# Sample convolution moved from GpSimd to VectorE, and one channel block of the prompt convolution moved the other way

## The chip, the cores and the metric

The kernel runs on one core of a Trainium2 chip. The metric is device time in microseconds (us), from one launch; lower is better. The engines are named as in the profile: PE is TensorE's matmul, PEld its weight load, DVE is VectorE, ACT is ScalarE, POOL is GpSimd, SP is SyncE, which here only starts transfers.

## The reference, cut to what matters

One step of a hybrid decoder layer for a prompt of 1024 tokens and for 8 sampled sequences of 4 tokens each. All data are float32.

- Mixer: a norm, then one input projection whose columns give queries, keys and values for stick-breaking attention (8 heads of 64) and the two halves of a GLU of 512 channels. The GLU rows enter a causal depthwise convolution of width 31.
- After it come a mixture of 16 experts and the gated residuals.

The convolution is the part that this case is about:

```python
def conv_module(glu_ext, w, b, ln_g, ln_b):
    y = lax.conv_general_dilated(glu_ext, w[:, None, :], (1,), 'VALID', ..., feature_group_count=CONV_CH) + b
    return jax.nn.silu(layernorm(y, ln_g, ln_b))

glu_ext = jnp.pad(glu, ((0, 0), (CONV_WIDTH - 1, 0), (0, 0)))        # prompt: 1024 tokens
glu_ext = jnp.concatenate([state_conv[l], glu], axis=1)              # samples: 8 x (30 + 4) rows
```

So each output column of a channel is a sum of 31 products and a bias: for 1024 prompt tokens, and for 32 sample tokens.

## The kernel before

Channels lie on the 128 partitions, in `NCH` = 4 blocks. `glu_x` (part of `low`) holds the padded prompt GLU, `glu_s` the sample GLU with its 30 old rows, `cw` the 31 weights, the bias and two more vectors of each channel, as one column each. The result goes into `cvT`, 1024 + 32 columns in each block. A tap of a block is one instruction on VectorE, `scalar_tensor_tensor`: out = x * weight + out, with the weight read from a column of `cw`; tap 0 is a `tensor_scalar` that brings in the bias.

The program is written by hand, one instruction list for each engine, with semaphores between them. `join(eng, n)` is a barrier: an engine drains, raises `phase` by one and waits until all five have raised it. Barriers 1, 2 and 3 part four stages:

1. Projection (up to 389 us): PE multiplies, ACT and DVE norm and evacuate, and DVE computes the convolution of the first 768 prompt tokens between its other work (`conv_taps`, L1614). At the end the sample tile goes through the same steps: DVE scales the sample queries and keys (L1680) and adds the last modulation row (`late_rows`, L1583); POOL multiplies by the norm weights (L714); PE turns; ACT writes the sample GLU into `glu_s` (L884) and raises `glu_sb` for the last time, to `NT` = 9; SP stores the results and waits for the stores (L554), then joins.
2. Attention (389 to 656 us), 16 cycles of two units each. DVE first clears some buffers (L1691 to L1695), copies the sample queries into a block-diagonal form (`q_bd`, 8 copies, L1699) and raises `qbd_done`, for which ACT waits before it starts its first sigmoid (L942). Then in each cycle DVE scans (L1711), multiplies (L1719), evacuates, and at the cycle's end does two taps of the convolution of the last 256 prompt tokens (`conv_tap`, L1772 and L1775): 4 blocks, so 8 instructions. In odd cycles a sample sequence's scan (L1740) and product (L1743) come first. In this stage POOL has one thing to do: the sample convolution, all four blocks at once, 128 columns: a multiplication into `cv_tmp` (L726) and an addition to `cvT` (L728) for each tap, 62 instructions with the first product (L724) and the bias (L730). Then POOL waits at barrier 2.
3. Layer norm of the convolution, output projection, residual and routing.
4. The experts: 20 passes, PE with weights streamed in.

`c` is a counter of an engine's own instructions: `c.put` makes one raise it, `c.wait(back=k)` waits until all but the last k are complete.

Of the kernel before, what the change touches and what calls it, by code (L numbers as in the profile page):

```python
# [8 lines left out]
ALU = mybir.AluOpType  # L9
# [3 lines left out]
P = 128  # L13
# [25 lines left out]
def decoder_step(nc, x_prompt, x_sample, cache_k, cache_v, state_conv, page_table, c_prompt, c_sample,  # L39
# [5 lines left out]
    SEQ, D = x_prompt.shape[1:]  # L45
    DB, DS = x_sample.shape[:2]
# [5 lines left out]
    CW, CC = conv_w.shape[1:]  # L52
    TAIL = CW - 1
    E, _, F = w_gate.shape[1:]
    EG = 4
    EPG = E // EG
    KD = D // P
    NTP = SEQ // P
    NT = NTP + 1
    TOK = SEQ + NS  # L60
    NPAIR = H // 2
    NCH = CC // P
# [39 lines left out]
    with ctx:  # L102
        def sb(name, shape, dt=F32):
            return ctx.enter_context(nc.sbuf_tensor(name, shape, dt))

        def sem(name):
            return ctx.enter_context(nc.semaphore(name))


        big = sb("big", [P, 24576])  # L110
        mid = sb("mid", [P, 8192])
        low = sb("low", [P, 9400])
        cvT = sb("cvT", [P, NCH, TOK])
# [11 lines left out]
        cw = sb("cw", [P, NCH, 36])  # L125
# [58 lines left out]
        glu_x = low[:, 0:NCH * GX].rearrange("p (c n) -> p c n", c=NCH)  # L184
        SX = TAIL + DS
        G0 = NCH * GX
        glu_s = low[:, G0:G0 + NCH * DB * SX].rearrange("p (c b n) -> p c b n", c=NCH, b=DB)
# [20 lines left out]
        O0 = 24576 - NPAIR * TOK  # L208
# [4 lines left out]
        S0 = 17416  # L213
# [3 lines left out]
        o_all = big[:, S0 + 912:S0 + 912 + AW]  # L217
        left_row = big[0:1, S0 + 1424:S0 + 1424 + P]
        left = big[:, S0 + 1552:S0 + 1553]
        cv_tmp = big[:, S0 + 1560:S0 + 1560 + P]  # L220
        assert S0 + 1560 + P <= O0
        v_new = xt[0:DS, 1, 0:AW]
        q_bd = xt[:, 0, :].rearrange("p (b c n) -> p b c n", b=DB, c=NPAIR)
        strip_sum = sb("strip_sum", [P, NS])
# [15 lines left out]
        def small(*shape):  # L240
# [7 lines left out]
            if len(shape) == 3:  # L248
# [51 lines left out]
        S = {n: sem(n) for n in names}  # L300
# [8 lines left out]
                   "eq_ready": ("s_left", DB), "part_ready": ("s_keep", 2 * DB), "hot_ready": ("s_at_sb", DB),  # L309
                   "row32_ready": ("s_o_all", DB), "slots_done": ("s_o_ps", DB)}  # L310
        S |= {n: S[m] for n, (m, _) in routing.items()}

        MM_ALL = NCHUNK * NTP + 1
        counted = {"hT_sb": 2 * NT, "mm_chunk": MM_ALL, "post_ps": 3 * NT}
        N0 = {n: counted.get(m, NT) for n, m in zip(third, first, strict=True)}
        N0 |= {n: n0 for n, (_, n0) in routing.items()}
        ada_in = [sem(f"ada_in{i}") for i in range(NEARLY)]
        late_in = [sem(f"late_in{i}") for i in range(NLBUF)]
# [36 lines left out]
        def join(eng, n):  # L355

            eng.drain().then_inc(phase, 1)
            eng.wait_ge(phase, ENGINES * n)
# [299 lines left out]
        def _(pool):  # L658
            c = Chain(pool, S["pool_c"])
# [55 lines left out]
                        .then_inc(S["qk_done"], 1)  # L715
            join(pool, 1)

            y_smp = cvT[:, :, SEQ:TOK].rearrange("p c (b n) -> p c b n", b=DB)
            t_smp = cv_tmp.rearrange("p (c b n) -> p c b n", c=NCH, b=DB)

            def per_channel(k):
                return cw[:, :, k:k + 1].unsqueeze(3).broadcast_to([P, NCH, DB, DS])

            c.put(pool.tensor_tensor(y_smp, glu_s[:, :, :, 0:DS], per_channel(0), ALU.mult))  # L724
            for tap in range(1, CW):
                c.put(pool.tensor_tensor(t_smp, glu_s[:, :, :, tap:tap + DS], per_channel(tap), ALU.mult))  # L726
                c.wait()
                c.put(pool.tensor_tensor(y_smp, y_smp, t_smp, ALU.add))  # L728
                c.wait()
            pool.tensor_tensor(y_smp, y_smp, per_channel(CW), ALU.add)  # L730
            join(pool, 2)

            for t in range(NT):
                pool.wait_ge(S["x1_tmp"], N0["x1_tmp"] + t + 1)
                pool.wait_ge(x_in[t % 2], 16 * ((NT + 1 - t % 2) // 2 + t // 2 + 1))
                n = P if t < NTP else NS
# [812 lines left out]
        def _(dve):  # L1549
            c = Chain(dve, S["dve_c"])  # L1550
            V = nc.vector
# [26 lines left out]
            def late_rows(w):  # L1578
                dve.wait_ge(S["late_used"], KD * (w - 1))
                dve.wait_ge(brow_in[w % 2], 16 * (w // 2) + 16)  # L1580
                if w >= 4:
                    dve.wait_ge(rows_stored[w % 2], 16)
                V.tensor_tensor(mrow[:, w % 2, :], bank[:, 2, 0:AC], brow[:, w % 2, :], ALU.add)\  # L1583
                    .then_inc(S["late_rows"], 1)
# [39 lines left out]
            for t in range(NTP):  # L1624
# [57 lines left out]
                            st[:, 32:36].unsqueeze(2).broadcast_to([P, 4, HD]), ALU.mult)\  # L1682
                .then_inc(S["qk_scaled"], 1)
            late_rows(NADA - 1)
            c.wait()
            join(dve, 1)

# [12 lines left out]
                                    qTs[pp, h // 2, :].rearrange("p (b n) -> p b n", b=DB)))  # L1700
            c.wait()
            dve.sem_inc(S["qbd_done"], 1)
            c.reset()

            def scan(u):
# [60 lines left out]
            def conv_tap(tap):  # L1766

                n0 = SEQ - 2 * P
                for ch in range(NCH):
                    out, x = cvT[:, ch, n0:SEQ], glu_x[:, ch, n0 + tap:SEQ + tap]  # L1770
                    if tap == 0:
                        c.put(V.tensor_scalar(out, x, cw[:, ch, 0:1], cw[:, ch, CW:CW + 1], ALU.mult, ALU.add))  # L1772
                    else:
                        c.wait(back=NCH - 1)
                        c.put(V.scalar_tensor_tensor(out, x, cw[:, ch, tap:tap + 1], out, ALU.mult, ALU.add))  # L1775

            for cy in range(CYCLES):
                u, b = 2 * cy, cy // 2
                if cy % 2 == 1:
                    stick_s(b)  # L1780
                scan(u)
                if cy >= 1:
                    evac_o(u - 2)
                if cy % 2 == 1:
                    evac_a_s(b)
                elif cy >= 2:
                    evac_o_s(b - 1)
                weigh(u)
                for n in PAGES[cy][1:2]:
                    evac_page(n)  # L1790
                scan(u + 1)
                weigh(u + 1)
                if cy >= 1:
                    evac_o(u - 1, b if cy % 2 == 1 else None)
                for n in PAGES[cy][3:4]:
                    evac_page(n)
                for tap in range(2 * cy, min(2 * cy + 2, CW)):
                    conv_tap(tap)
                for n in PAGES[cy][5::2]:
                    evac_page(n)  # L1800
# [65 lines left out]
            for t in range(NT):  # L1866
                s = t % 2
                n, kind = (P, 0) if t < NTP else (NS, 1)
# [287 lines left out]
```

## Time and profile before

| | before |
|---|---|
| median of 3 runs | 1373.02 us (1371.73 to 1373.78) |
| profiled execution | 1372.16 us |
| its span | 1370.4 us |
| PE busy | 1206.0 us, 88% |
| DVE busy | 607.4 us, 44% |
| ACT busy | 317.7 us, 23% |
| POOL busy | 256.4 us, 19% |
| mean granted TensorE clock | 0.947 |

The span runs from the first to the last instruction; the execution's own time is 1.8 us longer. A busy share is an average over four stages with different limits, so each stage is read by itself: by its chain of waits and by its instructions in order of time.

### The profile page before, as it was taken

Reading aid. Unit: us, or ns where it says so; the run is one execution under the profiler, and the core shown is the slowest. Engines: PE = TensorE matmul, PEld = TensorE weight load, DVE = VectorE, ACT = ScalarE, POOL = GpSimd, SP = SyncE. Lnnn points to the kernel's source line nnn. Section 1 sums busy time; section 2 is a strip of 40 time slices with the busy share of each in tenths; the row PEclk is TensorE's granted clock in tenths of the full one; section 3 lists DMA queues with packets and bytes.
Section 4 is the critical chain, followed back from the end, with each engine's and each line's share of the span. In section 5 each row is a group of like instructions: output and inputs, shape, how many; then the busy total and the mean of one; then the engine's idle time right before and its main releaser. Section 6 shows DMA issues by size and latency. Waiting matters only on the chain.

```text
span 1370.4 us, 17798 instructions
## 1 busy us (share of the span) xinstructions
PE 1206.0 (88%) x6137; PEld 558.9 (41%) x6137; DVE 607.4 (44%) x1134; ACT 317.7 (23%) x581; POOL 256.4 (19%) x301
## 2 busy tenths in 40 slices
PE   4899999999948888888898995449999999999995
PEld 2344444444425556555444453213333333333331
DVE  0000777777857988889444224501221212121211
ACT  2121222212135666666213021100000000001000
POOL 1011110111166000000011111201322232323232
PEclk9899999999969999999999997589999999999999
DMA  7933233322174555441622311899768887886653
GB/s 277 394 97 111 82 93 112 111 85 88 51 251 126 148 181 168 129 124 63 226 80 71 102 59 39 299 394 345 289 243 295 325 312 245 310 307 239 223 205 121
DMA packets 119545, 254.15 MB, mean 185 GB/s; under 512 B 16896, under 2 KB 30976, under 8 KB 119481
## 3 DMA queue, kind: packets, MB, share of 16 engines
q1 hardware_dynamic: 97937, 209.33, 44.5%
q0 software_dynamic: 17568, 39.35, 8.3%
q10 hardware_dynamic: 3984, 4.72, 1.0%
q8 instruction: 35, 0.57, 0.2%
q14 instruction: 21, 0.17, 0.0%
HBM read 392.29 MB, written 39.22 MB: 315 GB/s over the span
## 4 chain that ended last, share of the span: by engine, by line
PE 64%; DVE 10%; issue 7%; DMA 7%; SPq 5%; ACT 4%; POOL 1%; PEldq 0%; DVEq 0%; ACTq 0%; POOLq 0%; PEld 0%; another core or an unknown queue 0%
PE bank L1480 19%; PE bank L1221 17%; PE bank L1494 9%; PE bank L1383 5%; DMA big<-in_w_up_dram 2%; PE bank L1253 2%; DVE big L1711 2%; DMA big<-in_w_gate_dram 2%; PE bank L1269 2%; DMA xt<-in_x_prompt_dram 2%; SPq L472 2%; PE bank L1471 1%; ACT big L948 1%; DVE big L1719 1%; ACT big L942 1%
## 5 line engine op out<-in xcount | busy, mean ns | idle before, releaser
L1480 PE MATMUL bank<-big,mid 128*64 128x512 f32 x1280 | 291.1, 602 | 23.5 <-DMA big<-in_w_gate_dram 15.7
L1221 PE MATMUL bank<-big 128*128 128x512 f32 x640 | 285.4, 600 | 4.7 <-ACT big L847 3.8
L1221 PEld LDWEIGHTS bank<-big 128*128 128x128 f32 x640 | 119.4, 191 | 155.3 <-issue 151.2
L1480 PEld LDWEIGHTS bank<-big,mid 128*64 128x64 f32 x1280 | 90.3, 138 | 193.9 <-issue 191.1
L1614 DVE SCALAR_TENSOR_TENSOR cvT<-low,cw,cvT 128x256 f32<-128x256 f32 x360 | 156.6, 512 | 0.0
L1494 PE MATMUL bank<-big,mid 128*64 128x512 f32 x640 | 140.8, 592 | 0.8 <-ACT mid L1082 0.8
L1711 DVE TENSOR_TENSOR_SCAN big<-big 128x1024 f32<-128x1024 f32 (+7 forms) x64 | 84.4, 1359 | 26.1 <-ACT big L942 26.1
L2083 DVE TENSOR_TENSOR xt<-xt,bank 128x512 f32<-128x512 f32 x20 | 13.8, 688 | 165.5 <-ACT xt L1070 158.2
L704 POOL TENSOR_TENSOR st<-st,mhalf 128x16 f32<-128x16 f32 x9 | 27.1, 3012 | 311.2 <-DVE st L1642 299.0
L1494 PEld LDWEIGHTS bank<-big,mid 128*64 128x64 f32 x640 | 46.2, 137 | 91.7 <-issue 90.7
L2104 DVE TENSOR_TENSOR mid<-bank,low 128x512 f32<-128x512 f32 x40 | 25.8, 687 | 127.8 <-PE bank L1494 94.4
L737 POOL TENSOR_TENSOR low<-low,xt 128x1024 f32<-128x1024 f32 (+1 forms) x9 | 21.3, 2371 | 301.5 <-DVE low L1862 301.5
L1383 PE MATMUL bank<-mid,cvT 128*128 128x512 f32 (+1 forms) x144 | 65.9, 613 | 7.0 <-DVE cvT L1836 7.0
L1383 PE MATMUL bank<-mid,big 128*128 128x512 f32 (+1 forms) x144 | 63.3, 593 | 0.0
L1065 ACT ACTIVATE mid<-bank 128x512 f32<-128x512 f32 x20 | 12.0, 598 | 216.2 <-PE bank L1471 216.2
L778 POOL DMA_INDIRECT out_dram<-mid,o_col x20 | 20.1, 1006 | 216.5 <-DVE mid L2106 216.5
L1253 PE MATMUL bank<-big 64*128 64x512 f32 (+3 forms) x192 | 41.7, 541 | 21.3 <-ACT big L948 14.2
L1269 PE MATMUL bank<-identf,big 128*128 128x128 f32 x288 | 45.4, 301 | 7.9 <-ACT big L959 5.7
L1082 ACT ACTIVATE mid<-bank 128x512 f32<-128x512 f32 x20 | 11.9, 597 | 170.4 <-PE bank L1487 163.3
L942 ACT ACTIVATE big<-bank,nbb 128x1024 f32<-128x1024 f32 (+7 forms) x64 | 44.1, 744 | 29.3 <-PE bank L1257 29.2
L1775 DVE SCALAR_TENSOR_TENSOR cvT<-low,cw,cvT 128x256 f32<-128x256 f32 x120 | 50.8, 490 | 0.0
L959 ACT ACTIVATE big<-bank 128x512 f32<-128x512 f32 (+3 forms) x96 | 42.8, 496 | 28.2 <-PE bank L1269 28.1
(293 smaller groups left out, 1332.1 us busy)
## 6 DMA issues: line engine op xcount, KB each, us to landing
big<-in_w_gate_dram SPq DMA_DIRECT2D x42, 2048.0 KB
big<-in_w_up_dram SPq DMA_DIRECT2D x40, 2048.0 KB
big<-in_w_down_dram SPq DMA_DIRECT2D x40, 2048.0 KB
low<-in_w_ada_dram SPq DMA_DIRECT2D x32, 512.0 KB, 3.8
low<-in_cache_v_dram SPq DMA_DIRECT2D x64, 256.0 KB
big<-in_w_in_dram SPq DMA_DIRECT2D x5, 2048.0 KB, 19.7
mid<-in_w_ada_dram SPq DMA_DIRECT2D x16, 512.0 KB, 8.6
xt<-in_x_prompt_dram SPq DMA_DIRECT2D x16, 512.0 KB, 4.8
```

The costliest lines, as they stand in the source:

```text
L472: sp.dma_start(w_in_sb[:, :, cc * 512:(cc + 1) * 512], w_in[0, :, cc * 512:(cc + 1) * 512].rearrange("(k p) n -> p k n", p=P))\
L942: nc.scalar.activation(keep[w][h][:, WIDE[w] - K:WIDE[w]], flat[:, 1024 * h:1024 * h + K], ACT.Sigmoid, scale=-(HD ** -0.5), bias=nbb[:, 2 ...
L959: nc.scalar.activation(aT[u % 2][h][:, b0 * P:b1 * P], bank[:, 4 + (n - 1) % 2, 0:(b1 - b0) * P], ACT.Copy).then_inc(S["at_sb"], 1)
L1221: mm = pe.matmul(bank[:, 4 if cc == 2 else cc, :], hT[:, s, k, :], w_in_sb[:, k, cc * 512:(cc + 1) * 512], start=(k == 0), stop=(k == KD - 1))
L1253: pe.matmul(bank[:, 2 * h + c0 // 512, 0:n], stage[64 * h:64 * h + 64, s, 0, qb * P:(qb + 1) * P], stage[64 * h:64 * h + 64, s, 1, c0:c0 + ...
L1269: mm = pe.transpose(bank[:, 4 + (n - 1) % 2, (kb - b0) * P:(kb - b0 + 1) * P], sig[u % 2][h][:, kb * P:(kb + 1) * P], identf[:, :])
L1383: mm = pe.matmul(bank[0:n, 2 * (t % 2) + cc, :], cat[:, k % NPAIR, t * P:t * P + n], w_out_sb[:, k, cc * 512:(cc + 1) * 512], start=(k == ...
L1480: mm = pe.matmul(bank[half, 2 * s + w, :], xgT[:, s, k, half], w_sb[:, x, k, :], start=(k == 0), stop=(k == KD - 1))
L1494: mm = pe.matmul(bank[half, 6 + w, :], actT[:, s, k, half], wd_sb[:, x, k, w * 512:(w + 1) * 512], start=(k == 0), stop=(k == KF - 1))
L1614: c.put(V.scalar_tensor_tensor(out, src, cw[:, ch, tap:tap + 1], out, ALU.mult, ALU.add))
L1711: V.tensor_tensor_scan(kept, kept, kept, 1.0, ALU.mult, ALU.bypass).then_inc(S["scan_done"], 1)
L1775: c.put(V.scalar_tensor_tensor(out, x, cw[:, ch, tap:tap + 1], out, ALU.mult, ALU.add))
```

## The change

The sample convolution leaves POOL and goes to DVE, as one instruction of 32 columns for each tap and block: 31 x 4 = 124 instructions. Taps 0 to 17 (72 instructions) come after DVE's last instruction ahead of barrier 1, behind a new wait for ACT's last write of `glu_s`; taps 18 to 30 (52 instructions) come behind `qbd_done`, ahead of the first scan. In exchange, DVE's `conv_tap` covers three blocks instead of four, and POOL computes the fourth block of the last 256 prompt tokens: again a multiplication and an addition for each tap, 62 instructions in all, now of 256 columns instead of 128. POOL's tile `cv_tmp` grows to 256 columns.

```diff
-        cv_tmp = big[:, S0 + 1560:S0 + 1560 + P]
+        cv_tmp = big[:, S0 + 1560:S0 + 1560 + 2 * P]
...
             join(pool, 1)
 
-            y_smp = cvT[:, :, SEQ:TOK].rearrange("p c (b n) -> p c b n", b=DB)
-            t_smp = cv_tmp.rearrange("p (c b n) -> p c b n", c=NCH, b=DB)
-
-            def per_channel(k):
-                return cw[:, :, k:k + 1].unsqueeze(3).broadcast_to([P, NCH, DB, DS])
-
-            c.put(pool.tensor_tensor(y_smp, glu_s[:, :, :, 0:DS], per_channel(0), ALU.mult))
+            n0 = SEQ - 2 * P
+            own, last = cvT[:, NCH - 1, n0:SEQ], NCH - 1
+
+            def weight(k):
+                return cw[:, last, k:k + 1].broadcast_to([P, 2 * P])
+
+            c.put(pool.tensor_tensor(own, glu_x[:, last, n0:SEQ], weight(0), ALU.mult))
             for tap in range(1, CW):
-                c.put(pool.tensor_tensor(t_smp, glu_s[:, :, :, tap:tap + DS], per_channel(tap), ALU.mult))
+                c.put(pool.tensor_tensor(cv_tmp, glu_x[:, last, n0 + tap:SEQ + tap], weight(tap), ALU.mult))
                 c.wait()
-                c.put(pool.tensor_tensor(y_smp, y_smp, t_smp, ALU.add))
+                c.put(pool.tensor_tensor(own, own, cv_tmp, ALU.add))
                 c.wait()
-            pool.tensor_tensor(y_smp, y_smp, per_channel(CW), ALU.add)
+            c.put(pool.tensor_tensor(own, own, weight(CW), ALU.add))
+            c.wait()
             join(pool, 2)
...
             late_rows(NADA - 1)
+
+            def sample_taps(t0, t1):
+
+                for tap in range(t0, t1):
+                    for ch in range(NCH):
+                        out = cvT[:, ch, SEQ:TOK].rearrange("p (b n) -> p b n", b=DB)
+                        x = glu_s[:, ch, :, tap:tap + DS]
+                        if tap == 0:
+                            c.put(V.tensor_scalar(out, x, cw[:, ch, 0:1], cw[:, ch, CW:CW + 1], ALU.mult, ALU.add))
+                        else:
+                            c.wait(back=NCH - 1)
+                            c.put(V.scalar_tensor_tensor(out, x, cw[:, ch, tap:tap + 1], out, ALU.mult, ALU.add))
+
+            dve.wait_ge(S["glu_sb"], NT)
+            sample_taps(0, 18)
             c.wait()
             join(dve, 1)
...
             dve.sem_inc(S["qbd_done"], 1)
+            sample_taps(18, CW)
             c.reset()
...
             def conv_tap(tap):
 
                 n0 = SEQ - 2 * P
-                for ch in range(NCH):
+                for ch in range(NCH - 1):
                     out, x = cvT[:, ch, n0:SEQ], glu_x[:, ch, n0 + tap:SEQ + tap]
                     if tap == 0:
                         c.put(V.tensor_scalar(out, x, cw[:, ch, 0:1], cw[:, ch, CW:CW + 1], ALU.mult, ALU.add))
                     else:
-                        c.wait(back=NCH - 1)
+                        c.wait(back=NCH - 2)
                         c.put(V.scalar_tensor_tensor(out, x, cw[:, ch, tap:tap + 1], out, ALU.mult, ALU.add))
```

## Rows read from the trace of the kernel before

**Rows 1.** Page, part 2: DVE's busy tenths in 40 equal slices of the span.

```profile
DVE  0000777777857988889444224501221212121211
```

**Rows 2.** Chain of waits, 380 to 470 us: start us, us, what.

```profile
386.05 3.30 DMA g_d<-mods
...
393.04 0.03 DVEq L1702
...
395.75 2.49 DVE big L1711 x2
...
406.01 1.92 DVE cvT L1772 x4
...
410.31 0.61 DVE mid L1734
```

**Rows 3.** Timeline around barrier 1: start us, us, instruction, idle before it.

```profile
381.06 0.41 DVE L1583 TENSOR_TENSOR mods<-bank,mods 128x256 f32<-128x256 f32 x1
...
382.72 0.28 ACT L884 ACTIVATE low<-bank 128x128 f32<-128x128 f32 x1 [7.44 <-PE bank L1153]
...
389.50 0.08 DVE L1691 MEMSET big<- 128x1 f32 x4 [8.03 <-SPq L357]
```

**Rows 4.** Chain of waits, 434 to 656 us, its shares by line.

```profile
by line: issue 15.9%; PE bank L1253 10.7%; PE bank L1269 9.8%; ACT big L948 9.0%; DVE big L1711 8.5%; DVE big L1719 6.8%; ACT big L942 6.7%; PE bank L1308 6.0%; PE bank L1328 5.8%; PE bank L1295 4.0%; PE bank L1330 3.1%; ACT big L959 2.7%; 
```

**Rows 5.** DVE's waits, 434 to 656 us: in total, times, longest us.

```profile
DVE big L1711 <- ACT big L942: 22.5, 14, 3.8
```

**Rows 6.** Timeline of DVE: convolution taps of 256 columns.

```profile
428.87 4.48 DVE L1775 SCALAR_TENSOR_TENSOR cvT<-low,cw,cvT 128x256 f32<-128x256 f32 x8
...
446.24 0.87 DVE L1775 SCALAR_TENSOR_TENSOR cvT<-low,cw,cvT 128x256 f32<-128x256 f32 x2
...
446.24 3.25 DVE L1775 SCALAR_TENSOR_TENSOR cvT<-low,cw,cvT 128x256 f32<-128x256 f32 x8
```

**Rows 7.** DVE's groups by line and shape: busy us, mean ns.

```profile
L1824 DVE TENSOR_TENSOR cvT<-cvT,big 128x2048 f32<-128x2048 f32 x2 | 4.6, 2293 | 0.1
...
L1824 DVE TENSOR_TENSOR cvT<-cvT,big 128x128 f32<-128x128 f32 x1 | 0.3, 293 | 0.0
```

**Rows 8.** Timeline of DVE, routing: short instructions in a row.

```profile
857.87 0.23 DVE L1964 TENSOR_SCALAR mid<-ramp,mid 128x24 f32<-128x24 f32 x1
858.02 0.44 DVE L1967 TENSOR_REDUCE mid<-mid 128x18 f32<-128x288 f32 x1
...
858.87 0.15 DVE L1978 TENSOR_SCALAR mid<-mid 128x1 f32<-128x1 f32 x1
858.93 0.17 DVE L1980 CAST mid<-pass_i 128x18 f32<-128x18 int32 x1
```

**Rows 9.** Chain of waits, 390 to 392 us: first three of eight copies into q_bd.

```profile
390.85 0.17 DVE xt L1699
...
391.05 0.31 DVE xt L1699
...
391.39 0.17 DVE xt L1699
```

**Rows 10.** Timeline of POOL, 360 to 760 us.

```profile
363.05 2.54 POOL L711 TENSOR_TENSOR mid<-mid 128x1024 f32<-128x1024 f32 x1 [1.34 <-DVE mid L1656]
...
394.06 0.42 POOL L726 TENSOR_TENSOR big<-low,cw 128x128 f32<-128x128 f32 x1
...
395.10 0.41 POOL L726 TENSOR_TENSOR big<-low,cw 128x128 f32<-128x128 f32 x1
...
396.11 2.28 POOL L726 TENSOR_TENSOR big<-low,cw 128x128 f32<-128x128 f32 x1
...
433.74 0.41 POOL L730 TENSOR_TENSOR cvT<-cvT,cw 128x128 f32<-128x128 f32 x1
694.49 2.35 POOL L737 TENSOR_TENSOR low<-low,xt 128x1024 f32<-128x1024 f32 x1 [260.35 <-DVE low L1862]
```

**Rows 11.** L1614 on DVE, 363 to 366 us: duration ns min/median/max.

```profile
L1614 DVE SCALAR_TENSOR_TENSOR cvT<-low,cw,cvT x3: 472/475/2590, 362.9 to 365.8; 128x256 f32<-128x256 f32 x3
```

More of the change, by code:

```diff
@@ L219, in decoder_step @@
         left = big[:, S0 + 1552:S0 + 1553]
-        cv_tmp = big[:, S0 + 1560:S0 + 1560 + P]
-        assert S0 + 1560 + P <= O0
+        cv_tmp = big[:, S0 + 1560:S0 + 1560 + 2 * P]
+        assert S0 + 1560 + 2 * P <= O0
         v_new = xt[0:DS, 1, 0:AW]
```

## The prediction

> **What bounds the kernel now.** I read the busy slices first, then the chain of waits around attention, then the timelines of DVE and POOL there, since the change touches nothing outside 381 to 656 us. In the slices [rows 1] DVE is busy seven to nine tenths through projection and attention, so taking work from it looks promising; the chain says whether it is. Three stretches have to be told apart.
>
> Ahead of barrier 1 the chain runs through SP's last stores [rows 2]: the last transfer, issued at 386.05, has landed at 386.05 + 3.30 = 389.35, and only then is the barrier complete. DVE has ended its own work at 381.06 + 0.41 = 381.47 and starts again at 389.50, after 8.03 us of idling [rows 3]. That idle time is the room into which the change puts 72 taps.
>
> After the barrier the chain is DVE's [rows 2]: the copies up to 393.04, where `qbd_done` goes out, then ACT, then the first scan at 395.75, and the convolution from 406.01 to 410.31 behind it. Between `qbd_done` and the scan DVE waits 395.75 - 393.04 = 2.71 us. That is the room for the other 52 taps.
>
> From 434 us to 656 us the chain holds PE, ACT and DVE's scans and products; the convolution taps (L1775) are not in it [rows 4]. DVE, having done the taps at a cycle's end, waits for ACT's sigmoid ahead of its scan 14 times, 22.5 us in all [rows 5]. Shorter convolution there makes these waits longer and nothing else.
>
> **The change, part by part.**
>
> *A block less on DVE.* 31 instructions go. Start to start a tap of 256 columns takes (3.25 - 0.87) / 6 = 0.397 us [rows 6], so 31 x 0.397 = 12.3 us of DVE's work. What is it worth? In cycles 2 to 15 nothing, by the last paragraph: what is late next is ACT's sigmoid, which doesn't depend on the taps. Only cycle 0 has the taps on the chain [rows 2]: two of eight instructions in 410.31 - 406.01 = 4.30 us, 1.1 us. Bounds: 0 and 12.3 us gained. I take 1.1 us.
>
> *72 taps ahead of the barrier.* They can start when ACT's last write of `glu_s` is complete, 382.72 + 0.28 = 383.00 us [rows 3], say 383.05. No instruction of just this size is in the trace, so its cost is taken from two sides. From the long taps: a column costs (2293 - 293) / 1920 = 1.04 ns [rows 7], so 32 columns instead of 256 make 0.397 - 224 x 0.00104 = 0.164 us. From short instructions: one of 24 columns that reads one operand from a column, as the taps read their weight, has its successor start 0.15 us later, while one of a single column without that operand takes 0.06 us [rows 8]. With 8 more columns the first is 0.158 us. I take 0.16; the ends are 0.06 + 31 x 0.00104 = 0.09 and 0.20, where the copies of 64x32 stand [rows 9]. The waits with `back=3` cost nothing more: four taps back is 0.64 us, longer than any duration of this size. So 72 x 0.16 = 11.5 us, ending at 394.6 with 0.1 us to drain: 394.7 instead of 389.35, **+5.3 us**. At 0.09 it would be 6.5 us, ending at 389.6: +0.3; at 0.20, +8.2. Queued behind these taps is DVE's raise of `phase`, and behind that all five engines.
>
> The Trainium skill (VectorE: DVE Perf Modes, the section on the TRN2 errata) gives 58 cycles plus one for each column at 0.96 GHz for such an instruction; that is an estimate of 0.094 us, 6.8 us for 72, and a barrier only 0.6 us later. The same section says that the fixed term measured is nearer 150 cycles, and the short rows here lie between the two [rows 8].
>
> *The copies into q_bd.* POOL's instructions grow from 128 to 256 columns, and they hold DVE up. How, three rows show. A tap of 256 columns that meets POOL's L711 (1024 columns, 2.54 us [rows 10]) takes 2590 ns instead of 475 [rows 11]: it stood still for 2.1 us, nearly the whole of it. Conversely a POOL multiplication of 128 columns that meets DVE's scan takes 2.28 us instead of 0.41 [rows 10]. And with both busy, eight taps take 4.48 instead of 3.25 us [rows 6], (4.48 - 0.47) / 7 = 0.57 us each: they alternate with POOL's instructions one for one. So each excludes the other. How long POOL excludes DVE: its duration grows by (2.35 - 0.41) / 896 = 2.17 ns a column [rows 10], so 128 columns hold 0.28 us and 256 hold 0.55; the period of a POOL instruction, (395.10 - 394.06) / 2 = 0.52 us, becomes 0.52 + 0.28 = 0.80 us. The eight copies start alternately 0.20 and 0.34 us apart [rows 9]: two for each POOL instruction. Four pairs lose 0.28 us each: **+1.1 us**.
>
> *52 taps ahead of the first scan.* Alone they take 52 x 0.16 = 8.3 us, against a room of 2.71. But POOL's product stream runs beside them. By the pattern of the copies two taps pass for each POOL instruction, one in its free 0.25 us and one as it lets go: 26 x 0.80 = 20.8 us. Less the cover, **+18.1 us** before the first scan. Behind the taps wait the scan, and so PE's turning, ACT's evacuation and the next scores: all of cycle 0. Bounds: +5.6 without any blocking; with one tap for each POOL instruction, 52 x 0.80 = 41.6, +38.9. I take the middle one, since the copies are the nearest in size.
>
> The Trainium skill (SBUF — State Buffer, Who interferes with whom) calls the port pair of the two engines an exclusive lock that is held for a whole instruction. By that a tap would lose a whole POOL instruction each time, the +38.9; the copies [rows 9] speak for half of it.
>
> *POOL beside cycles 0 and 1.* POOL, done at 434.15 before [rows 10], has by the first scan issued some 6 during the clearing and copies (4.8 us) and 26 during the taps, of 62; 30 are left, each holding 0.28 us longer. Cycle 0 has 14 DVE instructions that can meet one (4 scans, 4 products, 6 taps): 14 x 0.28 = +3.9, and the two taps fewer give 1.1 back. In cycle 1 some 13 are left, 3.6 us, of which I put half on the chain. Together **+4.6 us** with the 1.1 counted here. Bounds: -3 (no blocking left) and +8. That POOL itself ends too late for barrier 2 is excluded: even at 2.28 us for each of 62 instructions it is done in 141 us, at 536 of 656.
>
> *Sum*: 5.3 + 1.1 + 18.1 + 4.6 = 29.1 us. The profiled execution took 1372.16 us, 0.86 below the median of 1373.02, so 1401.3 in its own terms; I say 1401.
>
> **The rivals.**
>
> - *Lighter blocking.* Three or more taps pass for each POOL instruction, or none is stopped: the 52 take 8.3 to 14 us, so +5.6 to +11.3. With 5.3 for the barrier, 0 to 1.1 for the copies and 4 to 5 for the later cycles, 15 to 23 us: 1387 to 1395. For it speaks that a tap of 32 columns works for 0.03 us only; against it the copies, as small as it.
> - *Full blocking.* One tap for each POOL instruction, as the long taps have it [rows 6]. POOL is then nearly done by the first scan, and cycles 0 and 1 lose their former blocking (12 taps by 0.57 - 0.40 us and a few scans and products, about -3): 5.3 + 1.1 + 38.9 - 3 = 42, so 1414.
> - *Faster, because DVE is what attention waits for.* If the chain's order hid a DVE limit, the 12.3 us would come off, and the sample taps would cost little: it needs taps of 0.088 us or less (6.3 us of room for 72), then 52 x 0.088 = 4.6, 1.9 over the cover. 1372.2 - 12.3 + 1.9 = 1362. The busy slices speak for it, the 14 waits and the short rows with a column operand against it. The point from which it decides is a tap of 0.16 us: at that, 11 us of added waiting already eat the whole 12.3.
> - *Nothing to see.* Taps of 0.09 us that hide, and no gain in attention: within 2.7 us of before.
>
> **How the numbers follow.** Forecast (two taps for each POOL instruction, 1396 to 1405): 0.45. Lighter blocking: 0.27. Full blocking: 0.17. Faster: 0.05; nothing to see: 0.03; still slower than full blocking: 0.03. About 0.2%, 2.7 us, is what a measurement can tell from no change. All but 0.08 ends slower. The range reaches from the lighter blocking with cheaper taps before the barrier (0.14 us, 1384) to full blocking (1416); it leaves out 0.05 + 0.03 + 0.03 and some of the edges. Faster 0.05, same 0.03, slower 0.92.
>
> **What the profile after would show.** The barrier: the first clearing instruction of attention (L1691 before) near 394.8 instead of 389.5, released by DVE rather than by SP. The short taps 0.16 us apart ahead of it, 0.4 us behind it, and there in step with POOL's instructions. The first scan near 420 instead of 395.75, and DVE idle little before it. Cycles 2 to 15 as long as before, with DVE's waits for L942 longer by some 0.8 us each. It would be wrong if the short taps cost under 0.1 us, if they pass POOL without stopping, or if the cycles after 466 us became shorter.

## The result, and the profile after

The changed kernel takes 1399.24 us (median of 4 runs, 1396.67 to 1401.57) against 1373.40 us of the kernel before (4 runs): 25.8 us more, a ratio of 1.019 with a 95% interval of 1.017 to 1.021. The profiled execution took 1399.0 us, with a span of 1397.2 us: 26.8 us more than the one before, both in its own time and in its span. Its line numbers are up to 17 higher (L1711 is now L1728, L942 is L943, L1699 is L1715).

The chain of waits of the changed kernel from 376 to 500 us (start us, us, what) answers to [rows 2] and [rows 9]:

```profile
383.26 0.29 ACT low L885
...
383.58 0.92 DVE cvT L1694 x4
384.50 11.06 DVE cvT L1697 x68
...
395.72 0.15 DVE big L1707 x4
...
397.15 0.54 DVE xt L1715
...
397.73 0.18 DVE xt L1715
...
397.94 0.48 DVE xt L1715
...
400.20 0.02 DVEq L1718
...
400.30 19.30 DVE cvT L1697 x52
...
419.69 2.65 DVE big L1728 x2
...
431.07 2.32 DVE cvT L1789 x3
...
435.83 0.61 DVE mid L1751
```

Three things are to be seen. SP's last transfer (386.05 us in [rows 2]) is gone from the chain: ahead of the barrier stand 72 short taps, and attention's first clearing instruction starts at 395.72 us instead of 389.50. The copies stand 0.58, 0.21 us apart in turn, where it was 0.34 and 0.20. And between `qbd_done` and the first scan, where DVE waited 2.71 us for ACT, 52 short taps fill 19.3 us, so that the scan waits for them: 419.69 us instead of 395.75.

The timeline of POOL in the changed kernel (start us, us, instruction) answers to [rows 10]:

```profile
402.31 0.61 POOL L726 TENSOR_TENSOR big<-low,cw 128x256 f32<-128x256 f32 x1
403.00 0.72 POOL L728 TENSOR_TENSOR cvT<-cvT,big 128x256 f32<-128x256 f32 x1
403.81 0.61 POOL L726 TENSOR_TENSOR big<-low,cw 128x256 f32<-128x256 f32 x1
...
420.21 2.47 POOL L726 TENSOR_TENSOR big<-low,cw 128x256 f32<-128x256 f32 x1
...
451.95 0.94 POOL L730 TENSOR_TENSOR cvT<-cvT,cw 128x256 f32<-128x256 f32 x1
```

Beside the taps POOL keeps its own pace, (403.81 - 402.31) / 2 = 0.75 us an instruction, and 52 taps in 19.3 us are 0.37 us each: two for each of POOL's instructions. When the scans come POOL is the one that stands still: 2.47 us instead of 0.61.

For the rest of attention, the waits of DVE (450 to 682 us, in total, times, longest) and the chain's shares by line for the same stretch answer to [rows 5] and [rows 4]:

```profile
DVE big L1728 <- ACT big L943: 30.9, 14, 6.0
DVE big L1757 <- ACT big L978: 9.3, 7, 2.2
```

```profile
by line: issue 15.4%; PE bank L1254 10.2%; PE bank L1270 9.9%; ACT big L949 8.6%; DVE big L1728 8.1%; DVE big L1736 7.1%; PE bank L1329 7.1%; ACT big L943 6.4%; PE bank L1309 5.7%; PE bank L1296 4.2%; PE bank L1331 3.3%; ACT big L960 3.1%; 
```

DVE does a quarter less of the long taps, and waits longer for ACT's sigmoids: 30.9 us in 14 waits instead of 22.5 for the prompt's, and 9.3 us instead of 4.8 for the samples' (L1757, before L1740). The long taps are not in the chain, as before. The first scan of cycle 4, first in the kernel before and then in the changed one, shows it at one place (the bracket is DVE's idle time before it, and for whom it waited):

```profile
466.75 2.29 DVE L1711 TENSOR_TENSOR_SCAN big<-big 128x1024 f32<-128x1024 f32 x1 [2.23 <-ACT big L942]
```

```profile
492.87 2.29 DVE L1728 TENSOR_TENSOR_SCAN big<-big 128x1024 f32<-128x1024 f32 x1 [3.04 <-ACT big L943]
```

0.81 us of DVE's work less, 0.81 us of waiting more. The table takes the kernels apart at the start of each cycle's first scan of the prompt (L1711 before, L1728 after), as the timelines of DVE give them (us; "barrier over" is the start of the first clearing instruction, "to the scan" the time from there to the first scan). Each row is one profiled execution; all runs stand in it and are told below.

| kernel | barrier over | to the scan | cycle 0 | cycle 1 | cycle 2 | cycle 3 |
|---|---|---|---|---|---|---|
| before | 389.50 | 6.25 | 21.97 | 18.72 | 14.68 | 15.63 |
| changed | 395.72 | 23.97 | 23.56 | 19.31 | 14.68 | 15.63 |
| e1, exchange of the block alone | 389.68 | 7.23 | 22.81 | 19.25 | 18.78 | 15.63 |
| e2, POOL idle | 395.05 | 11.89 | 20.02 | 17.02 | 14.67 | 15.63 |
| e3, POOL in halves | 395.80 | 16.90 | 21.16 | 17.91 | 16.01 | 15.62 |
| e4, all taps ahead | 404.11 | 7.18 | 22.81 | 18.23 | 18.45 | 15.63 |
| e5, no sample convolution | 389.24 | 5.70 | 20.04 | 17.17 | 14.68 | 15.62 |
| e6, late pieces | 389.51 | 5.71 | 20.49 | 15.98 | 14.68 | 15.62 |
| e7, late pieces, pages first | 389.41 | 5.71 | 20.77 | 15.99 | 14.66 | 15.62 |
| e8, pages first alone | 389.88 | 6.25 | 20.98 | 19.29 | 14.67 | 15.63 |

So the 26.8 us of the profiled executions are: 6.2 at the barrier (0.5 of them from ahead of the taps: ACT's write of `glu_s` starts at 383.26 instead of 382.72 [rows 3]), 17.7 between barrier and scan, 1.6 and 0.6 in cycles 0 and 1, nothing in cycles 2 and 3, and some 0.7 in all that follows.

Some differences in the table are not DVE's but TensorE's clock. The clock granted in cycle 1 was 0.82 in the kernel before, the changed one, e1 and e8, 0.90 or 0.91 in e2 to e5, and 1.00 in e6 and e7; in cycle 2 it was 1.00 everywhere but in e1 (0.82), e4 (0.81) and e3 (0.89). What that costs is read where the instructions are the same and POOL is idle: 22 matmuls of cycle 1, first in e5 and then in e6 (stretch in us, its length, PE's busy time and count, PEld, DVE, ACT, POOL, then the granted clock; the last two columns are the DMA's):

```profile
422.65:426.70 4.05, 3.85 (x22) 3.31 (x26) 4.05 (x11) 1.46 (x3) 0.00 (x0) 0.58 0.00 0
```

```profile
423.39:426.24 2.85, 2.34 (x22) 1.96 (x26) 2.85 (x8) 1.26 (x3) 0.00 (x0) 1.00 0.00 0
```

The first stretch is mostly at the lower of the clock's two levels (1.2 GHz), the second at the upper one (2.4 GHz), and the 1.20 us between them are the difference of cycle 1, 17.17 against 15.98 us.

### The profile page after: what moved, and what is told of

Its sections match the earlier page's. It is cut to its first block, busy times and chain, and to the rows that moved or that the text cites. A ratio compares the mean times of both kernels' runs of the same rounds, so it can differ in the third digit from the quotient of the medians.

```text
span 1397.2 us, 17891 instructions
## 1 busy us (share of the span) xinstructions
PE 1207.4 (86%) x6137; PEld 559.6 (40%) x6137; DVE 629.3 (45%) x1227; ACT 317.9 (23%) x581; POOL 268.2 (19%) x301
## 4 chain that ended last, share of the span: by engine, by line
PE 65%; DVE 12%; issue 7%; DMA 5%; SPq 5%; ACT 4%; POOL 1%; PEldq 0%; POOLq 0%; ACTq 0%; DVEq 0%; PEld 0%; another core or an unknown queue 0%
PE bank L1481 20%; PE bank L1222 17%; PE bank L1495 9%; PE bank L1384 5%; DMA big<-in_w_gate_dram 3%; DVE cvT L1697 2%; DVE big L1728 2%; PE bank L1254 2%; DMA xt<-in_x_prompt_dram 2%; PE bank L1270 2%; SPq L472 2%; ACT big L949 1%; PE bank L1472 1%; DVE big L1736 1%; PE bank L1111 1%
## 5 line engine op out<-in xcount | busy, mean ns | idle before, releaser
L1615 DVE SCALAR_TENSOR_TENSOR cvT<-low,cw,cvT 128x256 f32<-128x256 f32 x360 | 156.6, 512 | 0.0
L1728 DVE TENSOR_TENSOR_SCAN big<-big 128x1024 f32<-128x1024 f32 (+7 forms) x64 | 85.1, 1370 | 31.3 <-ACT big L943 31.2
L2121 DVE TENSOR_TENSOR mid<-bank,low 128x512 f32<-128x512 f32 x40 | 25.8, 686 | 129.7 <-PE bank L1495 89.3
L943 ACT ACTIVATE big<-bank,nbb 128x1024 f32<-128x1024 f32 (+7 forms) x64 | 44.1, 743 | 35.9 <-PE bank L1258 17.9
L1736 DVE TENSOR_TENSOR big<-big 128x1024 f32<-128x1024 f32 (+7 forms) x64 | 47.0, 772 | 0.2
```

Of the source, the lines that this page charges most:

```text
L943: nc.scalar.activation(keep[w][h][:, WIDE[w] - K:WIDE[w]], flat[:, 1024 * h:1024 * h + K], ACT.Sigmoid, scale=-(HD ** -0.5), bias=nbb[:, 2 ...
L1615: c.put(V.scalar_tensor_tensor(out, src, cw[:, ch, tap:tap + 1], out, ALU.mult, ALU.add))
L1728: V.tensor_tensor_scan(kept, kept, kept, 1.0, ALU.mult, ALU.bypass).then_inc(S["scan_done"], 1)
L1736: V.tensor_tensor(sig[w][h][:, 0:K], sig[w][h][:, 0:K], keep[w][h][:, WIDE[w] - K + 1:WIDE[w] + 1], ALU.mult).then_inc(S["a_done"], 1)
```

## The experiments

In e1 to e4 the kernel before, run beside them, had a median of 1371.26 us, in e5 to e8 1373.13 us, so kernels of different groups are compared by their ratios and by the table.

The theory: DVE's long taps are hidden in attention, so taking a block from them gains nothing; what costs is the waiting that the short taps add at two places where the other engines wait for DVE, and POOL's instructions, each of which excludes DVE's while it works. The rival: the long taps were a real gain, or the short taps are slow for some other reason than POOL.

**e1, the exchange of the block alone.** Against the changed kernel; the sample convolution's result is left out.

```diff
-            dve.wait_ge(S["glu_sb"], NT)
-            sample_taps(0, 18)
+            c.put(V.memset(cvT[:, :, SEQ:TOK], 0.0))
...
-            sample_taps(18, CW)
```

> The exchange of the prompt block alone: DVE takes three blocks, POOL the fourth; the sample convolution is left out (its 32 columns are zeros). Theory (attention does not wait for DVE's long taps; POOL's longer instructions only hold DVE up): the barrier is SP's again, the copies lose 0.85 us, and POOL's 62 instructions of 256 columns, with some 53 left at the first scan, hold up cycles 0 to 2 by 3 to 5 us: 1376 to 1380 us, never below the kernel before. Cycles 4 to 7 last 62.6 us as in both kernels. Rival (DVE's 12.3 us of long taps was a real gain that the sample taps ate up): about 1361 us, with each cycle 0.8 us shorter.

1378.52 us (6 runs), a ratio to the kernel before of 1.0051 (1.0032 to 1.0070): slower by 0.5%, in the range of the theory and far from the rival's 1361 us. DVE has 12 us less to do, and no cycle is shorter for it; cycles 4 to 7 last 62.6 us, as in both kernels. The copies lose 1.0 us, cycle 0 0.8, cycle 1 0.5, and cycle 2 4.1; cycles 0 to 2 together lose 5.5 us, a little more than the 3 to 5 expected. In cycle 2 POOL still works: its last instruction there starts at 453.02 us, where it had ended at 434.15 [rows 10]. But not all of the 4.1 us is DVE held up by POOL. The same 43 matmuls, first in the kernel before and then in e1 (columns as above):

```profile
446.42:448.70 2.28, 2.28 (x43) 1.68 (x43) 2.28 (x7) 0.06 (x1) 0.00 (x0) 1.00 0.83 214
```

```profile
451.70:455.30 3.60, 3.60 (x43) 2.09 (x43) 3.47 (x6) 0.00 (x0) 1.84 (x3) 0.61 0.40 119
```

With the turning ahead of them (granted clock 0.58 instead of 1.00 there) PE's lower clock makes 2.3 us of the 4.1; the other 1.8 lie ahead of that, where DVE's scans and products run beside POOL.

**e2, POOL idle.** Against the changed kernel; the fourth block of the last 256 prompt tokens is left out.

```diff
-            c.put(pool.tensor_tensor(own, glu_x[:, last, n0:SEQ], weight(0), ALU.mult))
-            for tap in range(1, CW):
...
+            c.put(pool.memset(cvT[:, NCH - 1, SEQ - 2 * P:SEQ], 0.0))
```

> The changed kernel without POOL's convolution (the fourth channel block of the last 256 prompt tokens is zeros), so DVE's sample taps run alone. Theory (POOL's instructions exclude DVE's): the 52 taps behind the barrier take 52 x 0.165 = 8.6 us instead of 19.3, the copies 1.6 us instead of 3.0, cycle 0 about 19 us instead of 23.6 and cycle 1 about 17: 16 to 19 us less than the changed kernel, 1380 to 1383 us. Rival (the taps are slow behind the barrier for another reason, as their place or their data): 19 us for the 52 taps still, and 1392 to 1397 us.

1380.48 us (5 runs), ratio 1.0066 (1.0045 to 1.0087): the theory's number. DVE's timeline shows the same instructions as in the changed kernel, without POOL beside them:

```profile
396.48 1.62 DVE L1703 COPY xt<-qTs 64x32 f32<-64x32 f32 x8
398.25 8.54 DVE L1685 SCALAR_TENSOR_TENSOR cvT<-low,cw,cvT 128x32 f32<-128x32 f32 x52
406.94 2.29 DVE L1716 TENSOR_TENSOR_SCAN big<-big 128x1024 f32<-128x1024 f32 x1 [0.15 <-DVE cvT L1685]
```

52 taps take 8.5 us, 0.16 each, where beside POOL they took 19.3; neither their place nor their data is slow. Cycle 0 is 3.5 us shorter than in the changed kernel (20.0 us, where 19 had been expected), and cycle 1 2.3 us, of which 1.2 are PE's matmuls at a higher granted clock.

**e3, POOL in halves.** Against the changed kernel; the same sums, in 124 instructions of 128 columns.

```diff
-            n0 = SEQ - 2 * P
-            own, last = cvT[:, NCH - 1, n0:SEQ], NCH - 1
+            for h in range(2):
+                n0 = SEQ - 2 * P + h * P
+                own, tmp = cvT[:, last, n0:n0 + P], cv_tmp[:, h * P:(h + 1) * P]
...
```

> POOL computes its block in two halves of 128 columns, 124 instructions instead of 62; the same sums. Theory (two taps pass for each POOL instruction, whatever its length): the 52 taps take 26 x 0.52 = 13.5 us instead of 19.3, so the first scan starts 6 to 6.5 us earlier; POOL then runs on into cycle 3, and what it costs there is 0 to 3 us; cycle 0 is 2 to 3 us shorter: 1390 to 1394 us. Rival (POOL simply takes its share of the time, so that only its total of columns counts): 19 us for the taps, no change within 2 us of 1399.

1390.66 us (4 runs), ratio 1.0137 (1.0111 to 1.0164); the profiled span, 1388.8 us, is 8.4 below the changed kernel's. The timeline of DVE:

```profile
397.23 2.14 DVE L1717 COPY xt<-qTs 64x32 f32<-64x32 f32 x8
399.51 13.04 DVE L1699 SCALAR_TENSOR_TENSOR cvT<-low,cw,cvT 128x32 f32<-128x32 f32 x52
412.70 4.69 DVE L1730 TENSOR_TENSOR_SCAN big<-big 128x1024 f32<-128x1024 f32 x2 [0.15 <-DVE cvT L1699]
```

And two lines of POOL's, four instructions apart:

```profile
400.32 0.40 POOL L728 TENSOR_TENSOR big<-low,cw 128x128 f32<-128x128 f32 x1
...
402.33 0.40 POOL L728 TENSOR_TENSOR big<-low,cw 128x128 f32<-128x128 f32 x1
```

The taps take 13.0 us: 0.25 each, half of the (402.33 - 400.32) / 4 = 0.50 us from one POOL instruction of 128 columns to the next. POOL has the same columns to do, so a division of time by columns is out; what counts is how long one POOL instruction shuts DVE out, and that two taps pass by it.

**e4, all taps ahead of the barrier.** Against the changed kernel.

```diff
-            sample_taps(0, 18)
+            sample_taps(0, CW)
...
-            sample_taps(18, CW)
```

> All 124 sample taps stand ahead of barrier 1, where POOL is idle; none behind it. Theory: 124 x 0.164 = 20.3 us from 383.6, so the barrier is complete near 404 instead of 395.6 us; the first scan follows 7.3 us later, near 411 instead of 419.7; POOL has some 53 instructions left then instead of 29, which costs cycles 0 to 2 another 1 to 3 us: 1391 to 1394 us. Rival (a tap costs the same 0.37 us on either side, and only the first ones are cheap): barrier near 415, 1398 to 1404 us.

1391.90 us (4 runs), ratio 1.0145 (1.0118 to 1.0171). The timeline of DVE:

```profile
384.36 19.58 DVE L1697 SCALAR_TENSOR_TENSOR cvT<-low,cw,cvT 128x32 f32<-128x32 f32 x120
404.11 0.15 DVE L1707 MEMSET big<- 128x1 f32 x4 [0.17 <-DVEq L357]
```

All the taps together delay the barrier by 14.6 us, and the first scan comes at 411.29 us, 8.4 us earlier than in the changed kernel, because where POOL is idle the same 52 taps cost less than half. Part is given back in cycle 2 (18.45 us), into which POOL, which begins later, works; as in e1, 2.3 of the 3.8 us are PE's matmuls at a lower clock (0.60 granted).

**e5, the kernel before without the sample convolution.** Its result is left out; POOL is idle in attention.

```diff
-            c.put(pool.tensor_tensor(y_smp, glu_s[:, :, :, 0:DS], per_channel(0), ALU.mult))
-            for tap in range(1, CW):
...
+            c.put(pool.memset(cvT[:, :, SEQ:TOK], 0.0))
```

> The kernel before without any sample convolution (its 32 columns are zeros), so POOL is idle through attention. It prices what POOL's instructions of 128 columns cost before the change. Theory: the copies 0.5 us, cycle 0 1.2 us and cycle 1 1.7 us shorter, the other cycles as they were: 3.4 us below the kernel before, a ratio of 0.9975. Rival (POOL beside the first cycles was free, since they wait for transfers): no difference.

1368.40 us (12 runs), ratio 0.9969 (0.9957 to 0.9980): POOL's sample convolution, off the chain by every wait, cost 0.3% of the kernel before. By the table it is 0.55 us at the copies, 1.9 in cycle 0 and 1.5 in cycle 1. Of the last, 1.4 us are PE's matmuls, at a granted clock of 0.82 in the kernel before and 0.90 here; whether POOL's work lowered the clock there is not shown.

**e6, the sample convolution in late pieces on DVE.** This is the version that the runs point to. Against the kernel before; POOL's part goes, `cv_tmp` grows to 992 columns, and the four blocks of the long taps stay on DVE.

```diff
...
+            def sample_products(ch):
+                x = glu_s[:, ch, :, 0:DS]
+                x = bass.AP(x.tensor, x.offset, list(x.ap) + [[1, CW]])
+                w = cw[:, ch, 0:CW].unsqueeze(1).unsqueeze(1).broadcast_to([P, DB, DS, CW])
+                c.put(V.tensor_tensor(cv_tmp.rearrange("p (b n k) -> p b n k", b=DB, n=DS), x, w, ALU.mult))
+
+            def sample_sums(ch):
+                y = cvT[:, ch, SEQ:TOK]
+                c.wait()
+                c.put(V.tensor_reduce(y, cv_tmp.rearrange("p (m k) -> p m k", k=CW), AX_X, ALU.add))
+                c.wait()
+                c.put(V.tensor_scalar(y, y, cw[:, ch, CW:CW + 1], None, ALU.add))
...
                     conv_tap(tap)
+                if cy % 2 == 1:
+                    (sample_products, sample_sums)[b % 2](b // 2)
```

> A version drawn from the runs: DVE computes the sample convolution, but as one product of 32 x 31 columns and one sum over the 31 taps for each block, and these pieces (1.1 to 1.6 us each) stand at the ends of the odd cycles, where DVE waits 2 to 3 us for ACT's sigmoid; POOL does none of it, and all four blocks of the prompt stay on DVE. Theory: the pieces are hidden, and the gain of the run without sample convolution stays: 3 us below the kernel before, ratio 0.998. Rival (DVE's total work is what attention waits for): 8 pieces x 1.3 = 10 us more, 7 above the kernel before.

1368.52 us (12 runs), ratio 0.9972 (0.9957 to 0.9987): faster than both kernels, and as fast as leaving the convolution out. In DVE's timeline the pieces stand ahead of the even cycles' first scans, which still wait for ACT:

```profile
429.03 1.17 DVE L1768 TENSOR_TENSOR big<-low,cw 128x992 f32<-128x992 f32 x1
...
431.69 3.41 DVE L1698 TENSOR_TENSOR_SCAN big<-big 128x768 f32<-128x768 f32 x2 [1.49 <-ACT big L929]
...
459.79 1.19 DVE L1773 TENSOR_REDUCE cvT<-big 128x32 f32<-128x992 f32 x1
...
461.99 4.47 DVE L1698 TENSOR_TENSOR_SCAN big<-big 128x1024 f32<-128x1024 f32 x2 [0.73 <-ACT big L929]
```

DVE's waits for this sigmoid from 430 to 656 us sum to 14.6 us, against 23.2 in e5: 8.6 us of work have gone into waiting that was there. One product of 992 columns (32 tokens by 31 taps), one sum and the addition of the bias take 1.17, 1.19 and 0.24 us for a block, where 31 short taps take 31 x 0.16 = 5.0 us.

**e7, the late pieces, and the pages first in cycle 0.** Against e6: in cycle 0 the long taps stand behind the evacuation of the last pages.

```diff
-                for tap in range(2 * cy, min(2 * cy + 2, CW)):
-                    conv_tap(tap)
                 for n in PAGES[cy][5::2]:
                     evac_page(n)
+                for tap in range(2 * cy, min(2 * cy + 2, CW)):
+                    conv_tap(tap)
```

> The version with the late pieces, and in cycle 0 the two taps of the long convolution moved behind the evacuation of the last pages, for which PE waits. Theory (only in cycle 0 the long taps are on the chain): another 2.5 to 3.2 us, so 5.5 to 6.5 us below the kernel before, ratio 0.9955. Rival (the pages are late anyway, for their transfers): as the version without the move.

1368.28 us (12 runs), ratio 0.9973 (0.9956 to 0.9989), not to be told from e6: the theory missed, and the rival holds. The chain of waits of e7 says why, though it isn't the transfers:

```profile
402.59 1.09 PE bank L1282 x4
403.68 3.57 PE bank L1256 x16
407.25 0.67 PE bank L1282 x4
```

The page that DVE is to evacuate comes from PE, which first turns the first unit's 16 blocks (L1256). DVE now waits there 3.98 us. In e6 the taps stood in that place for 2.96 us, and DVE waited another 0.83 us behind them: with POOL idle they were not on the chain.

**e8, the pages first, in the kernel before.** The same move alone, POOL as before.

> The kernel before with nothing but the move of cycle 0's two long taps behind the evacuation of the last pages; POOL computes the sample convolution as before. Theory: the taps leave the chain, 2.5 to 4 us less, ratio 0.9975. Rival (the pages are late anyway): no difference.

1370.85 us (12 runs), ratio 0.9992 (0.9975 to 1.0008): no difference that can be told. The theory missed here too. By the table cycle 0 is 1.0 us shorter, and 0.6 of it come back in cycle 1. So beside POOL's instructions of 128 columns the eight taps were last by some 1.0 us only; the chain of waits, which follows what ended last, does not show what came close behind.

## Why the prediction was right, and which step was not

- *A block less on DVE gains nothing in cycles 2 to 15.* Shown: 14.68 and 15.63 us for cycles 2 and 3 in both kernels, and 0.81 us more waiting ahead of cycle 4. The cleanest pair is e2 and e5, both with POOL idle, with three and with four blocks on DVE: 14.67 and 15.63 against 14.68 and 15.62 us.
- *72 taps delay the barrier by 5.3 us.* 5.7 us, beside 0.5 that came from ahead of them. 68 taps take 11.14 us, 0.16 each, as both rows for it had said [rows 6 to 8]. By the Trainium skill (VectorE: DVE Perf Modes, the section on the TRN2 errata) 58 cycles and one for each column make an estimate of 0.094 us, and the 150 cycles named there one of 0.19 us. The measured 0.16 us lies between the two.
- *The copies lose 1.1 us.* 3.01 instead of 2.16 us, 0.85; 1.62 us in e2, where POOL is idle.
- *52 taps delay the first scan by 18.1 us.* 23.97 - 6.25 - 0.85 = 16.9 us. Two taps for each POOL instruction is what happened, and e3 shows it again at half the length; the term is 1.2 us too large since a POOL instruction's period is 0.75 us, not 0.80: it grows by 0.23 us with 128 more columns, where L737's duration had given 0.28. e2 is the proof that it is POOL: 0.16 us a tap without it. The Trainium skill (SBUF — State Buffer, Who interferes with whom) calls the port pair of the two engines an exclusive lock. The trace agrees in so far as POOL holds the taps up, but 0.37 us a tap is half of a POOL instruction and not a whole one, so the rival of full blocking did not come.
- *POOL beside cycles 0 and 1 costs 4.6 us.* This is the term that was most mis-sized: 1.6 + 0.6 = 2.2 us. In cycle 0 it charged 0.28 us for each of 14 instructions. Up to the first long tap the scans and products lose (431.07 - 419.69) - (406.01 - 395.75) = 1.1 us, where 8 x 0.28 = 2.2 were charged: the four of 1024 columns lose 0.2 us each, the four of 128 under 0.1. The taps' part held: six beside the longer instructions take 435.83 - 431.07 = 4.76 us, where eight had taken 4.30, so +0.5, and 6 x 0.28 - 1.1 = 0.6 had been charged. In cycle 1 it took 13 of POOL's instructions as left. POOL starts only six there (the first at 443.50 us, the last at 451.95), as it had gone on at its own pace while DVE waited for PE and ACT at the end of cycle 0. They cost DVE 0.9 us up to its first page of the cycle, where 1.8 had been charged, and 0.3 came back from PE, whose L1329 took 2.43 us where it had taken 2.76. What the two taps fewer gave back in cycle 0 they could give only beside POOL. DVE's copy behind the taps, in the changed kernel, e2 and e5:

```profile
435.76 0.68 DVE L1751 COPY mid<-bank 128x512 f32<-128x512 f32 x1
```

```profile
419.46 0.69 DVE L1739 COPY mid<-bank 128x512 f32<-128x512 f32 x1 [1.08 <-PE bank L1284]
```

```profile
407.47 0.69 DVE L1723 COPY mid<-bank 128x512 f32<-128x512 f32 x1 [0.36 <-PE bank L1284]
```

  With POOL idle DVE waits there for PE, with six taps as with eight, and cycle 0 lasts 20.02 and 20.04 us. (That they agree so closely is chance: e6, with e5's instructions in this cycle, took 20.49.)
- *Sum*: 29.1 predicted, 26.8 in the profiled executions, 25.8 in the medians. The terms that were too large (1.2, 2.4 and, at the copies, 0.25 us) make 3.85 us; 0.4 more at the barrier, 0.5 ahead of it and 0.7 after cycle 3 make 1.6 of it back. That part is luck: no row had told of the 0.5, and the 0.7 is within what one execution differs from another. From the first scan of cycle 4 to that of cycle 15 the ten profiled executions take 173.6 to 176.2 us; cycle 13, for one, took 18.64 us in the changed kernel at a granted clock of 0.82, and 15.99 us in the kernel before at 1.00.

What stays open is why TensorE's clock fell where it did. Ahead of the slow stretch of e5 PE had waited 1.22 us for DVE, ahead of the same stretch of e6, which stayed fast, 1.24 us; in e1 it had waited 1.30 us. So it is not shown that POOL's work brought the clock down in the cycles where both are seen.

## What to carry to other kernels

A stage in which an engine is busy eight tenths can still have room in it and none at its edges: before moving work, look for whose wait ends last at the place where it goes, and put it where that engine waits for another (here the ends of the odd cycles), not ahead of a barrier or a first instruction. Count short instructions by their distance start to start, and add for each the time in which POOL shuts DVE out; work on POOL that nobody waits for can still cost the kernel something, here 0.3%. Before a difference between two executions of a stage is put down to the change, compare the clock granted in it. An order that repeats a small instruction 31 times may fit into one product with an overlapping view and one sum.

## What the runs showed of the hardware

- Two of DVE's taps of 32 columns pass for each POOL `tensor_tensor`: 0.37 us a tap beside 256 columns, 0.25 beside 128, 0.16 alone. POOL is not slowed by them: beside the taps 256 columns take 0.75 us from start to start, as they do while DVE waits (439.49 - 437.99 = 1.50 us for two).
- Beside DVE's long instructions it is the other way round: a POOL instruction of 0.61 us takes 2.47 us when a scan of 1024 columns runs, and the scans and products of 1024 columns lose some 0.2 us more each in cycle 0 when POOL's instructions have 256 columns instead of 128.
- A VectorE product that reads 32 windows of 31 overlapping elements and a weight repeated 32 times takes 1.17 us for 992 columns, no more than one without overlap takes for 1024 columns (1.225 us, L1880 of the kernel before).
- The same 22 matmuls took 3.85 us of PE's time at a granted clock of 0.58 and 2.34 us at 1.00 (cycle 1 of e5 and e6).
